# Order of the MLA up-projections and place of the out-projection weight split in a two-layer hybrid-attention block

### What is the reference?

```python
p = modulate(x, g, shift, scale) @ even_w_in            # width 416 (MLA) + 768 (SWA)
# mla_mixer
cq, ckv, k_pe = p[:, :256], p[:, 256:384], p[:, 384:416]
q  = rms_norm(cq,  q_norm_g)  @ w_uq                    # 8 heads x (64 + 32)
kv = rms_norm(ckv, kv_norm_g) @ w_ukv                   # 8 heads x (64 k + 64 v)
q_nope, q_pe = q[..., :64], rope(q[..., 64:])
k = concat(kv[..., :64], rope(k_pe) shared by the heads)
a = softmax(concat(q_nope, q_pe) @ k.T / sqrt(96)) @ kv[..., 64:]
# swa_mixer gives b; then
y = concat(a, b) @ even_w_out
# shift, scale and gates come from  silu(c) @ ada_w + ada_b
```

### Which lines change?

Chunk 3 is still q half 0, but chunk 4 is now kv half 0, chunk 5 q half 1 and chunk 6 kv half 1, so units 6 and 7 both stay in their slots until the end. The high and low parts of units 8 and 9 (out-projection), which were made behind unit 6 and behind unit 7, are made in four pieces of 512 columns each, one piece per MLA step in steps 1 to 8. The four loads of `k_pe` are issued behind unit 6's weights and the two `ada` loads that follow them, no longer behind all units. The loads of q for pair 0 go into another buffer and wait only for chunk 3's stores, those of k and v for chunk 4's. adaLN product 13 moves behind the last tile of kv half 0, products 14 and 15 into q half 1.

```diff
-        pe_raw, x_first = pt[1][1], pt[0][1]
+        pe_raw, x_first = pt[1][1], pt[1][0]
...
-            [dict(n=384, ...)] * 2 + [plain_chunk] * 2,
+            [dict(n=384, ...), plain_chunk] * 2,
...
-                  (4, 5): [8], (5, 2): [9], (5, 5): [10], (6, 2): [11], (6, 5): [12], (6, 8): [13], (6, 11): [14],
-                  (7, 3): [15]}
+                  (4, 5): [8], (5, 2): [9], (5, 5): [10], (6, 2): [11], (6, 5): [12], (7, 5): [13], (6, 8): [14],
+                  (6, 11): [15]}
...
                         if p == 0:
-                            sp.wait_ge(t_free, ada_round(0, ADA_FIRST + 14) + 1)
                             stages_stored(sp, base("mla", "st") - 3 * NT)
                         elif p == 1:
                             sp.wait_ge(t_free, base("mla", "t"))
+                        else:
+                            stages_stored(sp, base("mla", "st"))
...
-                        stages_stored(sp, base("mla", "st") - (0 if p > 1 else NT))
+                        if p == 0:
+                            stages_stored(sp, base("mla", "st") - 2 * NT)
...
                 for i in late:
                     early_unit(i)
+                if n == 6:
+                    sp.wait_ge(kpe_out, 16 * NT)
+                    for g in range(4):
+                        sp.dma_start(pe_raw[:, :, g * ROPE_D:(g + 1) * ROPE_D], ...).then_inc(pe_in, 16)
...
-                if layer == 0:
-                    sp.wait_ge(kpe_out, 16 * NT)
-                    for g in range(4):
-                        sp.dma_start(pe_raw[:, :, g * ROPE_D:(g + 1) * ROPE_D], ...).then_inc(pe_in, 16)
...
-                    for kn, k0, n in ((2, 0, 384), (1, 2, 512)):
-                        weights(u)
-                        for half in range(2):
+                    for half in range(2):
+                        for kn, k0, n, u in ((2, 0, 384, u0 + 6), (1, 2, 512, u0 + 7)):
+                            if half == 0:
+                                weights(u)
...
-                    for n in (6, 7):
-                        evict(2 * n - 9)
-                        evict(2 * n - 8)
-                        split(n)
+                    for c in range(3, 7):
+                        evict(c)
+
+            def out_piece(n, piece):          # ScalarE
+                u, cols = base("out0", "w") + n, slice(512 * piece, 512 * piece + 512)
+                if piece == 0:
+                    act.wait_ge(mm_done, in_done(0, 6, NT - 1))
+                    w_loaded(u)
+                A(w_hi[:, u % 2, cols], w_raw[:, u % 2, cols], ACT.Copy).then_inc(w_hi_done if piece == 3 else piece_hi, 1)
...
+                    if a.first and k in range(1, 9):
+                        out_piece((k - 1) // 4, (k - 1) % 4)
...
+            def out_piece(n, piece):          # VectorE
+                u, cols = base("out0", "w") + n, slice(512 * piece, 512 * piece + 512)
+                if piece < 3:
+                    dve.wait_ge(piece_hi, 3 * n + piece + 1)
+                    V.tensor_sub(w_lo[:, u % 2, cols], w_raw[:, u % 2, cols], w_hi[:, u % 2, cols].bitcast(fp32))
+                else:
+                    dve.wait_ge(w_hi_done, u + 1)
+                    minus_hi(w_lo[:, u % 2, cols], w_raw[:, u % 2, cols], w_hi[:, u % 2, cols], w_lo_done)
...
-                        dst, at = ((mla_q, mla_kv)[(c - 3) // 2], (c - 3) % 2 * n)
+                        dst, at = ((mla_q, mla_kv)[(c - 3) % 2], (c - 3) // 2 * n)
```

More of the change, by code:

```diff
@@ L264, in build @@
         ada_out = [sem("ada_out0"), sem("ada_out1")]
-        mm_done = sem("mm_done")
+        mm_done, piece_hi = sem("mm_done"), sem("piece_hi")
         acc_evac = sem("acc_evac")
@@ L376, in build @@
              dict(n=256, norms=[], gains=[], rope=(heads_of(0, 2, 64), 32))] +
-            [dict(n=384, norms=[], gains=[], rope=(heads_of(0, 4, MLA_D, NOPE, MLA_D), 16))] * 2 + [plain_chunk] * 2,
+            [dict(n=384, norms=[], gains=[], rope=(heads_of(0, 4, MLA_D, NOPE, MLA_D), 16)), plain_chunk] * 2,
             [plain_chunk] * 3 +
@@ L714, in _ @@
                     early_unit(i)
-            for layer in range(2):
-                names = [("mla", "swa"), ("na", "gqa")][layer]
-                nm, nf = ("norm1", "norm2") if layer == 0 else ("norm3", "norm4")
-                if layer == 0:
+                if n == 6:
                     sp.wait_ge(kpe_out, 16 * NT)
@@ L723, in _ @@
                             .then_inc(pe_in, 16)
-                else:
+            for layer in range(2):
+                names = [("mla", "swa"), ("na", "gqa")][layer]
+                nm, nf = ("norm1", "norm2") if layer == 0 else ("norm3", "norm4")
+                if layer:
                     stages_stored(sp, base("in1", "st") + LT + 2 * NT)
@@ L956, in in_projection @@
                 u, ev = base(name, "w"), base(name, "ev")
+                u0 = u
                 pe.wait_ge(t_free, base(name, "t"))
@@ L999, in in_projection @@
                             ev += NT
-                        u += 1
             def attention(name, a):
@@ L1429, in split @@
                 def split(n):
-                    c = n // 2 if n // 2 < len(IN_CHUNKS[layer]) else 2 * (n - len(IN_CHUNKS[layer])) - 2
+                    c = n // 2 if n // 2 < len(IN_CHUNKS[layer]) else n - 1
                     tiles = in_tiles(layer, c)
@@ L1474, in in_projection @@
                 if layer == 0:
-                    for n in (6, 7):
-                        evict(2 * n - 9)
-                        evict(2 * n - 8)
-                        split(n)
+                    for c in range(3, 7):
[5 more added lines that the diff above has]
+                    w_loaded(u)
+                A(w_hi[:, u % 2, cols], w_raw[:, u % 2, cols], ACT.Copy)                    .then_inc(w_hi_done if piece == 3 else piece_hi, 1)
             def attention(name, a):
@@ L1930, in in_projection @@
                 if layer == 0:
[L1931 to L1934, removed]
+                    for c, u, first in ((3, 6, 0), (4, 7, 0), (5, 6, NT), (6, 7, NT)):
+                        chunk(c, u, first)
+            def out_piece(n, piece):
[6 more added lines that the diff above has]
+                    minus_hi(w_lo[:, u % 2, cols], w_raw[:, u % 2, cols], w_hi[:, u % 2, cols], w_lo_done)
             def attention(name, a):
@@ L2270, in in_projection @@
                 if layer == 0:
-                    for n in (6, 7):
-                        chunk(2 * n - 9, n)
-                        chunk(2 * n - 8, n, NT)
+                    for c, u, first in ((3, 6, 0), (4, 7, 0), (5, 6, NT), (6, 7, NT)):
+                        chunk(c, u, first)
             def attention(name, a):
```

### Where does the old version spend its time?

How to read it: one execution, slowest core, us unless ns; L and a number is a source line. 1 busy time by engine, 2 the same in 40 slices (tenths; PEclk the granted TensorE clock), 3 DMA queues, 4 the chain that set the end, 5 groups by cost and what they waited for, 6 DMA issues and landing times.

```text
span 1823.0 us, 26964 instructions
## 1 busy us (share of the span) xinstructions
PE 1700.7 (93%) x10042; PEld 1360.7 (75%) x10042; DVE 1020.2 (56%) x1927; ACT 646.0 (35%) x1089; POOL 271.1 (15%) x396
## 2 busy tenths in 40 slices
PE   5898799899999999999969989997989899999998
PEld 1877466567898888888757878885667688888886
DVE  3666355672837777777737483166743644444445
ACT  1413455572421212212314432235643433332342
POOL 0413233230300000000000031135421200000000
PEclk9999899999999999999989999998999999999999
DMA  8578532204542343443384444362502433332243
GB/s 298 172 257 280 130 74 57 45 6 140 169 108 77 109 138 100 131 128 107 124 144 139 146 166 145 111 175 71 140 10 83 144 86 104 104 92 70 88 131 127
DMA packets 258658, 224.27 MB, mean 123 GB/s; under 512 B 67484, under 2 KB 218411, under 8 KB 258562
## 3 DMA queue, kind: packets, MB, share of 16 engines
q1 hardware_dynamic: 249540, 202.50, 37.2%
q0 software_dynamic: 7008, 18.79, 3.6%
q10 hardware_dynamic: 2016, 1.71, 0.3%
HBM read 193.71 MB, written 29.25 MB: 122 GB/s over the span
## 4 chain that ended last, share of the span: by engine, by line
PE 80%; DVE 5%; DMA 5%; ACT 3%; issue 3%; SPq 2%; POOL 2%; ACTq 0%; DVEq 0%
PE ps L1189 29%; PE ps L817 10%; PE ps L818 10%; PE ps L819 10%; PE ps L1011 5%; PE ps L1093 4%; PE ps L1056 4%; DMA w_raw<-in_ffn_down 2%; PE ps L1199 2%; PE ps L1048 1%; PE ps L874 1%; ACT arena L1486 1%; PE ps L1173 1%; PE ps L1174 1%; PE ps L1175 1%
## 5 line engine op out<-in xcount | busy, mean ns | idle before, releaser
L817 PE MATMUL ps<-w_hi,act_hi 128*128 128x512 f32 (+2 forms) x952 | 369.8, 388 | 23.8 <-DVE act_lo L1675 22.8
L1675 DVE TENSOR_TENSOR w_lo<-w_raw,w_hi 128x2048 fp32r<-128x2048 f32 (+3 forms) x114 | 209.5, 1838 | 294.6 <-ACT w_hi L1340 294.6
L818 PE MATMUL ps<-w_lo,act_hi 128*128 128x512 f32 (+2 forms) x952 | 365.3, 384 | 0.0
L819 PE MATMUL ps<-w_hi,act_lo 128*128 128x512 f32 (+2 forms) x952 | 365.0, 383 | 0.0
L1340 ACT ACTIVATE w_hi<-w_raw 128x2048 fp32r<-128x2048 f32 (+3 forms) x110 | 172.3, 1567 | 304.4 <-PE ps L819 242.4
L1189 PE MATMUL ps<-act_lo,w_hi 128*128 128x512 f32 (+1 forms) x912 | 277.8, 359 | 0.0
L1189 PE MATMUL ps<-act_hi,w_hi 128*128 128x512 f32 (+1 forms) x912 | 276.1, 357 | 0.0
L1189 PE MATMUL ps<-act_hi,w_lo 128*128 128x512 f32 (+1 forms) x912 | 274.3, 355 | 0.0
L817 PEld LDWEIGHTS ps<-w_hi,act_hi 128*128 128x128 f32 x952 | 180.1, 189 | 64.6 <-issue 26.0
L819 PEld LDWEIGHTS ps<-w_hi,act_lo 128*128 128x128 f32 x952 | 179.8, 189 | 34.0
L818 PEld LDWEIGHTS ps<-w_lo,act_hi 128*128 128x128 f32 x952 | 180.1, 189 | 32.9
(11 more groups left out here) (129 smaller groups left out, 2005.3 us busy)
## 6 DMA issues: line engine op xcount, KB each, us to landing
arena<-in_ada_w SPq DMA_DIRECT2D x44, 1024.0 KB, 9.1
w_raw<-in_ffn_up SPq DMA_DIRECT2D x88, 512.0 KB, 5.2
w_raw<-in_ffn_down SPq DMA_DIRECT2D x88, 256.0 KB, 3.1
w_raw<-in_odd_w_in SPq DMA_DIRECT2D x20, 512.0 KB, 4.6
arena<-mods SPq DMA_DIRECT2D x16, 512.0 KB, 6.7
proj_odd<-arena POOLq DMA_DIRECT2D x26, 256.0 KB, 2.6
x_after_mix<-arena SPq DMA_DIRECT2D x10, 512.0 KB, 2.9
arena<-x_after_mix SPq DMA_DIRECT2D x10, 512.0 KB, 4.7
```

The source lines that it names most:

```text
L817: mm(out_, s_hi, m_hi, start=start, stop=False)
L818: mm(out_, s_hi, m_lo, start=False, stop=False)
L819: return mm(out_, s_lo, m_hi, start=False, stop=stop)
L1675: V.tensor_sub(out_, full, hi.bitcast(fp32)).then_inc(sem_, 1)
```

### What were the times without the change?

| what | value |
|---|---|
| time, median of 3 runs | 1827.79 us (1826.64 to 1829.14) |
| the profiled execution | 1824.68 us, span 1823.0 us |
| TensorE busy | 1700.7 us, 93% of the span |
| VectorE, ScalarE, GpSimd busy | 1020.2, 646.0, 271.1 us |
| mean granted TensorE clock | 0.979 |
| DMA | 224.27 MB, mean 123 GB/s |

### Faster or slower?

New time over old: 0.9972, so close to no change.

| | before | after |
|---|---|---|
| time, median | 1829.76 us (12 runs, 1826.64 to 1833.91) | 1824.93 us (12 runs, 1818.79 to 1827.58) |
| ratio, 95% interval | | 0.9972 [0.9961, 0.9983] |
| the profiled execution | 1824.68 us, span 1823.0 | 1823.15 us, span 1821.5 |
| mean granted clock | 0.979 | 0.979 |

The kernel is faster by 4.8 us of medians (3.1 to 7.1 by the interval), where 9 were forecast. The page after, busy time by engine: TensorE has 0.8 us less than before, VectorE 3.7 us more.

What follows compares the result with a forecast made beforehand. TensorE was taken to set the end except in two gaps made by DMA. Savings of 7, 1.5 and 2.5 us, 11 us, less 2 us for the pieces, gave 9 us: 1819 us, between 1813 and 1825.5.

Steps and rivals of the forecast that it cites:

- first two terms: Before MLA's first transposes: the 7.0 us wait for k nearly closes, 7 us, and transposes leave the lower clock, about 1.5 us.
- One reading of the forecast: At TensorE's 7.0 us wait before MLA: k is read back only after the last kv tile is stored.
- That DMA decides it: Ahead of MLA: DMA share is 1.08; with k_pe loads moved to shares 0.78 and 0.61, head loads land a few microseconds early.
- half of the adaLN gap: In the up-projections: later products 13 and 14 give back half of TensorE's 4.7 us wait for an adaLN load, 2.5 us.
- the 11: Saving claimed around the up-projections and MLA's start, before the pieces' cost: 7, 1.5 and 2.5 us, 11 us together.
- the pieces, charged with 2 us: In MLA: most of the 8.4 us for splitting both units hides on partly idle ScalarE and VectorE; 2 us charged.
- The strongest case against: In MLA and both gaps: 8.4 us of pieces show, first gap grows 2.5, second closes by half; about 1835 us; slower: 0.06.

### Why the forecast of 9 us became 4.8

**What made the kernel faster.** The cause of the gain is that k of the first pair of heads comes back from HBM earlier, because the first half of kv is now computed and stored ahead of the second half of q, and because the small loads of k_pe, the part of the key that all heads share, are issued well before it and no longer right in front of q's and k's loads in SyncE's queue. Counted from the start of adaLN product 10, the last of these small products ahead of the up-projections, k's load is issued after 28.5 us instead of 36.1, and TensorE's wait for k fell from 7.03 us to 1.40. With k's load made to wait for the stores of all four chunks, the changed kernel took 1836.1 us, 0.3% slower than before, about 11 us slower than the change (0.61% of 1830 by the two ratios). Its chain of waits shows why: the last tile's store takes 3.5 us and k's load another 3.5, and with that wait nothing on TensorE covers either. The forecast's first two terms, 7 us for the wait and 1.5 for transposes that no longer start at the lower clock, are nearly borne out: the profile has 5.6 and 1.3 (from k's landing to the first row minima 7.78 us before, 6.46 after). One reading of the forecast was wrong, without harm to these terms: k was not held up until the last kv tile was stored. In the kernel before its load waited for the first half of kv only, and was issued at 185.32 us, ahead of the last tile's store at 185.43.

**That DMA decides it is right in the outcome.** The forecast said that the DMA engines are full there and that moving the loads of k_pe ahead lets k land a few microseconds before TensorE asks. It landed 1.4 us late in the profiled execution, and in time in three other traces of the changed kernel, those without the bias table's store, with the table's buffer moved and with idle waits added. With the k_pe loads put back behind all weights, and k still free to load early, the kernel took 1830.34 us, ratio 1.0000 to before: k's gap was 6.16 us. Neither part of the change gave a gain without the other. The four loads are 3072 pieces of 128 bytes, 0.39 MB, which by an estimate from the 311 GB/s of that stretch before would need 1.3 us; putting them back lengthened the gap by 4.8 us (1.40 to 6.16). Part of that passes before k's load is issued: issuing the four took SyncE 12.5 us there, against 5.2 at their early place, and k's load went out 4.0 us later after product 10; it then took 7.03 us to land instead of 4.60. That the loads left a full stretch for one with room, as the forecast had it, the shares do not show: while SyncE issued the four, the share of the DMA engines was 0.94 before the change and 0.95 after. The Trainium skill, page "DMA: Bandwidth & Descriptors", section "Why small descriptors are slow (HBM only)", says that each packet carries a fixed overhead, 27% for 256 bytes. The trace agrees in direction, as the gap grew by more than the bytes need, but no run here separates the overhead from the order of the queue.

**First step that failed: half of the adaLN gap, 2.5 us.** The forecast counted half of TensorE's wait for an adaLN load as saved, because two of the products come later. The wait fell by less in each pair of traces: from 4.66 to 3.84 us in the two profiled executions, from 4.61 to 2.87 with the bias table's store cut from both kernels, and from 6.53 to 5.85 with the table's buffer moved in both. That is 0.7 to 1.7 us. The two last pairs are each of one chip; in these traces the gap differs more from chip to chip than by the change, so 5.85 must not be held against 4.66, or against the 4.65 of another chip. The stage from product 10 to MLA's first row minima still saved 9.8, 9.3 and 10.5 us of the 11, as its matmuls ran at a higher clock: TensorE's idle time there fell by 6.0 to 7.6 us where the forecast had 9.5, and its busy time by 1.8 to 3.8 where it had 1.5 (in the profiled pair the clock was 0.86 before and 1.00 after). That the gain came out so near its sum is in part luck, two errors that cancel, and the missing half is not lost in this stage.

**Second: the pieces, charged with 2 us.** The pieces are the split of out-projection weights into high and low parts, moved into MLA. Alone in the kernel before they cost 3.5 us (1.3 to 5.5). Of it, 1.9 us is in MLA (125.1 to 126.95 us; 126.8 to 126.95 in every trace with pieces), about what was charged, though cutting made the work itself larger: 13.0 us on the two engines for both units, not the 8.4 that the forecast took from two whole splits. The other 1.3 to 1.6 us is at the start of the out-projection, which the forecast did not look at: behind the same 1.89 us wait the granted clock was 0.81 to 0.84 in the 9.2 us that follow, in all seven traces whose kernels have the pieces, and 1.00 in all four without. Why the pieces bring it on, no run shows.

**Third: a term that the sum did not have.** In the FFN of layer 0, 500 us behind the change, TensorE's wait for weights behind the store of the bias table is 16.8 to 17.1 us in the kernel before and with the pieces alone, and 21.2 to 21.9 in all five traces of kernels with the new order and the store. The store itself moves the same 960 packets and 3.91 MB. This 4.2 us is in the traces, and the profiled execution after the change is only 1.5 us shorter than the one before. But it isn't shown to be the missing half in the timed runs: with the store cut from both kernels the change brought 2.8 us (1819.15 to 1816.36), not more. What lengthens the store is open. It isn't the pieces and not the length of SyncE's queue. In the kernel before with the table's buffer moved, on a chip where the kernel before was not profiled as it is, it landed after 45.6 us and not 38.9, and the wait was 23.35; the changed kernel with the same edit on that chip had 44.0 and 21.9. So the slower landing is not shown to be the new order's own work.

**The sum.** Counted from product 10 up to layer 0's last normalisation of the attention half, the changed kernel is 7.3 us earlier in the profiled pair, 6.1 in the pair without the table's store and 6.5 in the pair with the table's buffer moved. In the profiled pair that is -9.8 in the projections, +1.9 in MLA, -1.0 in SWA and +1.6 for the clock in the out-projection; the other two have no saving in SWA (+0.1 and +0.7), so that one is not the change's. Product 10 itself started 1.9 us later in the profiled execution after the change, a scatter that either order shows (148.2 to 151.1 us over all eleven traces). So of the 9 us forecast some 6 to 7 are there at that point, and the interval of the timed gain, 3.1 to 7.1, reaches that far. Behind it the three pairs give back 3.9 us (the wait in the FFN), 2.5 (of it 1.5 in the second layer's attention, with a clock of 0.84 instead of 0.89) and nothing. How much of that belongs to the timed 4.8 stays open. The strongest case against, that all 8.4 us of pieces show and k's gap closes only by half, did not come: k's gap closed by 5.6 of 7.0 us, and of the pieces 1.9 us showed in MLA.

### What carries over to other kernels?

Where a stage's first operands come back through HBM, order the work ahead of it so that what it needs first is stored first, and issue the small loads of that stage early, not right in front of the load that matters: here the two parts were worth nothing without each other. Compare a stage only between traces of one chip: a gap of 5.85 us looked like a loss beside another chip's 4.65 and was a small saving beside its own chip's 6.53. Before work is moved into a stage with idle engines, look also at what starts behind it: nearly half the price of the pieces was paid in the next stages, by the clock.

### What did the runs show of the hardware that was not expected?

- One store of 3.91 MB in 960 packets, issued by GpSimd beside weight loads, took 38.8 to 38.9 us to land in three traces of one order, 43.2 to 44.0 us in five of another, and 45.6 us in one of the first order with its HBM buffers declared in another order, on a chip that has no trace of the first order without that edit. Its share of the DMA engines in the 47 us around it went from 55.9% before to 64.1% after the change for the same bytes.
- After the same wait of 1.89 us TensorE's granted clock over the next 9.2 us was 1.00 in all four traces without the pieces and 0.81 to 0.84 in all seven with them. After the change it was 0.50 from 410.3 to 413.5 us, and a 128x512 matmul took 0.63 us there, at 1.2 GHz, against 0.40 us just before, at 2.4 GHz.
- After the adaLN gap a product took 1.93 or 1.94 us in six traces, behind waits of 4.53 to 6.53 us, and 1.33 in one behind 4.61; it took 1.53 and 1.07 in two behind 3.48, and 1.07 in two behind 2.95 and 2.87.
- Issuing four loads of 96 KB in pieces of 128 bytes held SyncE's queue for 5.2 us at one place 23.8 us before adaLN product 10, and for 11.7 and 12.5 us at another 14.2 us behind it. The share of the DMA engines over these stretches was 0.95, and 0.94 and 1.05, and hardly tells them apart.
